# A two-layer hybrid decoder step: weight transposes, key-page loads, splits and evacuations put in another order

## The diff under test

It reorders four places.

1. Output stage: TensorE makes the transposes of tile t-1 after the second half of tile t for every t from 1; before, those of tiles 0 and 1 stood in the middle of later matmuls. VectorE makes the low half of tile t-1's transposes ahead of the mean and the normalized rows of tile t, not after them.
2. Spatial stage: the transposes of the spatial weights come after the third tile, not the second, and those of the sample weights together with them, not after the fifth tile; they use a bank of the gating. The copies and subtractions of these weights move with them.
3. The key pages of the sample sequences 0 and 1 are loaded in the branches stage, not in the spatial stage.
4. Merge stage: gates of piece 1 are loaded ahead of the first weights, and VectorE makes its first weight split ahead of the first sums, not after the second.

```diff
@@ -51,7 +51,7 @@
 
 WID = 3 * P + H
 PRE_BRANCH, PRE_MERGE, PRE_OUT = 4, 4, 4
-NK, NV, PRE_PAGES = 3, 2, 2
+NK, NV = 3, 2
 
 
 class Region:
@@ -491,6 +491,8 @@
             last.then_inc(y_ready, 1)
             if not normed:
                 continue
+            if t:
+                evac(t - 1)
             dve.wait_ge(ss_r, t + 1)
             if t >= 2:
                 dve.wait_ge(rs_r, t - 1)
@@ -501,8 +503,6 @@
                 dve.wait_ge(tr_r, t - 1)
             nc.vector.scalar_tensor_tensor(hn[0:n, t % 2, :], xt[0:n, t % NX, :], rs[0:n, t % 2:t % 2 + 1],
                                            gain[0:n, :], ALU.mult, ALU.mult).then_inc(hn_r, 1)
-            if t:
-                evac(t - 1)
         if normed:
             evac(NT - 1)
             dve.drain().then_inc(g.dve_through, 1)
@@ -539,19 +539,15 @@
                 pe.wait_ge(m_lo, t - FIRST + 1)
                 pe.wait_ge(y_ready, t - FIRST + 1)
                 for k in range(KT):
-                    if normed and t == FIRST and k == KT // 2:
-                        transposes(t - 2)
                     unit(t, 0, k, yps0[t % 4])
             if t >= 2:
                 pe.wait_ge(y_ready, t - 1)
             for k in range(KT):
                 if t == 0:
                     wait_split(pe, KT + k)
-                if normed and 2 <= t < FIRST and k == KT // 2:
-                    transposes(t - 2)
                 last = unit(t, 1, k, yps1[t % 2])
             last.then_inc(y_ps, 1)
-            if t >= FIRST and normed:
+            if t and normed:
                 transposes(t - 1)
         if normed:
             pe.wait_ge(aw_lo, KT)
@@ -1371,7 +1367,6 @@
     g.unit_banks = [wps[0], zps[1], zps[0]]
     value_taken, value_units = g.value_taken, g.value_units
     constants_done = g.sem("g", l)("zq")
-    k_in = [g.sem("g", l)(f"k{b}") for b in range(PRE_PAGES)]
     u_ready, u_used = g.sem("g", l)("z"), g.sem("g", l)("wu")
 
     w_in = [S(f"win{i}") for i in range(NST)]
@@ -1411,12 +1406,6 @@
                 sp.dma_start(g.lp[:, i, b * H:(b + 1) * H],
                              g.cache_logf[bass.ds(l, 1), bass.ds(at, 1), :, :]
                              .rearrange("a c p n -> (a c p) n")).then_inc(l_in, 16)
-        for b in range(PRE_PAGES):
-            for i in range(NPG):
-                at = sp.value_load(g.pages[0:1, NPG * b + i:NPG * b + i + 1], min_val=0, max_val=N_POOL - 1)
-                sp.dma_start(g.kpg[:, b, i, :],
-                             g.cache_k[bass.ds(l, 1), bass.ds(at, 1), :, :]
-                             .rearrange("a c p n -> (a c p) n")).then_inc(k_in[b], 16)
         for t in range(NT):
             if t == NT - 1:
                 sp.wait_ge(vb_r, NT)
@@ -1435,9 +1424,13 @@
         nc.scalar.activation(gvb[:, :], gvb[:, :], ACT.Copy, scale=0.5).then_inc(gvb_r, 1)
         for t in range(NT):
             n = ROWS[t]
-            if t == 5:
+            if t == 2:
+                for i in range(2):
+                    act.wait_ge(ws_ps, i + 1)
+                    nc.scalar.activation(w_hi_s[:, 4 * i:4 * i + 4, :],
+                                         wps[i][:, :].rearrange("p (g t) -> p g t", g=4), ACT.Copy).then_inc(ws_hi, 1)
                 act.wait_ge(wb_ps, 1)
-                nc.scalar.activation(wbT[:, :, :], wps[0][0:64, :].rearrange("p (g t) -> p g t", g=H),
+                nc.scalar.activation(wbT[:, :, :], gps[0][0:64, :].rearrange("p (g t) -> p g t", g=H),
                                      ACT.Copy).then_inc(wb_r, 1)
             z = zps[t % 2][0:n, :]
             act.wait_ge(z_ready, t + 1)
@@ -1453,11 +1446,6 @@
             if t:
                 act.wait_ge(ms_r, t)
             nc.scalar.activation(thv[0:n, :], g2[0:n, :], ACT.Square, scale=0.5, accum_out=ss[0:n, :]).then_inc(ss_r, 1)
-            if t == 0:
-                for i in range(2):
-                    act.wait_ge(ws_ps, i + 1)
-                    nc.scalar.activation(w_hi_s[:, 4 * i:4 * i + 4, :],
-                                         wps[i][:, :].rearrange("p (g t) -> p g t", g=4), ACT.Copy).then_inc(ws_hi, 1)
             if t < PT_:
                 act.wait_ge(vb_r, t + 1)
                 if t >= 2:
@@ -1526,7 +1514,6 @@
 
         link(nc.gpsimd.affine_select(out=ws[:, :, :], in_=ws[:, :, :], compare_op=ALU.is_ge, fill=0.0, base=0,
                                      pattern=[[0, H], [-1, P]], channel_multiplier=1))
-        pool.sem_inc(ws_m, 1)
         pool.wait_ge(cst2, 16 * DB)
         link(nc.gpsimd.affine_select(out=wb[:, :, :], in_=wb[:, :, :], compare_op=ALU.is_ge, fill=0.0, base=0,
                                      pattern=[[0, H], [-1, 64]], channel_multiplier=1))
@@ -1571,6 +1558,11 @@
         dve.wait_ge(gvb_r, 1)
         for t in range(NT):
             n = ROWS[t]
+            if t == 2:
+                for i in range(2):
+                    dve.wait_ge(ws_hi, i + 1)
+                    nc.vector.tensor_tensor(w_lo_s[:, 4 * i:4 * i + 4, :], wps[i][:, :].rearrange("p (g t) -> p g t", g=4),
+                                            w_hi_s[:, 4 * i:4 * i + 4, :].bitcast(F32), ALU.subtract).then_inc(ws_lo, 1)
             z = zps[t % 2][0:n, :]
             dve.wait_ge(sq_r, t + 1)
             nc.vector.scalar_tensor_tensor(sqv[0:n, :], sqv[0:n, :], 1.0 / GC, z, ALU.add, ALU.mult).then_inc(w3_r, 1)
@@ -1587,11 +1579,6 @@
             dve.wait_ge(rs_r, t + 1)
             nc.vector.scalar_tensor_tensor(g2[0:n, :] if t < PT_ else vs[:, :], g2[0:n, :], rs[0:n, 0:1],
                                            gvb[0:n, :], ALU.mult, ALU.mult).then_inc(vb_r, 1)
-            if t == 0:
-                for i in range(2):
-                    dve.wait_ge(ws_hi, i + 1)
-                    nc.vector.tensor_tensor(w_lo_s[:, 4 * i:4 * i + 4, :], wps[i][:, :].rearrange("p (g t) -> p g t", g=4),
-                                            w_hi_s[:, 4 * i:4 * i + 4, :].bitcast(F32), ALU.subtract).then_inc(ws_lo, 1)
             if t < PT_:
                 dve.wait_ge(vh_r, t + 1)
                 nc.vector.tensor_tensor(vl[:, t % 2, :], g2[:, :], vh[:, t % 2, :].bitcast(F32),
@@ -1608,11 +1595,8 @@
                 for k in range(4):
                     last = nc.tensor.transpose(wps[i][:, k * P:(k + 1) * P], ws[:, 4 * i + k, :], g.ident[:, :])
                 last.then_inc(ws_ps, 1)
-
-        def sample_weights():
-            pe.wait_ge(ws_m, 2)
             for k in range(H):
-                last = nc.tensor.transpose(wps[0][0:64, 64 * k:64 * k + 64], wb[:, k, :], g.ident[0:64, 0:64])
+                last = nc.tensor.transpose(gps[0][0:64, 64 * k:64 * k + 64], wb[:, k, :], g.ident[0:64, 0:64])
             last.then_inc(wb_ps, 1)
 
         def gating(t):
@@ -1622,6 +1606,7 @@
                 pe.wait_ge(vl_r, t + 1)
                 if t == 0:
                     pe.wait_ge(ws_lo, 2)
+                    pe.wait_ge(wb_r, 1)
                 for p in range(PAIRS):
                     cols = slice(p * P, (p + 1) * P)
                     last = three(nc, gps[2 * (t % 2) + p // 2][:, 256 * (p % 2):256 * (p % 2) + 256],
@@ -1629,7 +1614,6 @@
                                    w_hi_s[:, 2 * p:2 * p + 2, :], w_lo_s[:, 2 * p:2 * p + 2, :])], True, True)
             else:
                 pe.wait_ge(vb_r, NT)
-                pe.wait_ge(wb_r, 1)
                 for p in range(PAIRS):
                     last = nc.tensor.matmul(gps[2 * (t % 2)][:, P * p:P * p + P], vs[:, p * P:(p + 1) * P],
                                             wbT[:, 2 * p:2 * p + 2, :], start=True, stop=True)
@@ -1637,8 +1621,6 @@
 
         def first_piece(c):
             at, n = CHUNKS[c]
-            if c == 0:
-                pe.wait_ge(wb_r, 1)
             for k in range(KT):
                 kk = slice(k % 4 * P, k % 4 * P + P)
                 if c == 0 and k % 4 == 0:
@@ -1665,12 +1647,10 @@
                 last = three(nc, zps[t % 2][0:n, :],
                              [(g.h_hi[:, k, r], g.h_lo[:, k, r], hi, lo)], k == 0, k == KT - 1)
             last.then_inc(z_ready, 1)
-            if t == 1:
+            if t == 2:
                 spatial_weights()
             if t >= 2:
                 gating(t - 2)
-            if t == 4:
-                sample_weights()
         first_piece(0)
         gating(NT - 2)
         pe.wait_ge(g2_r, NT - 1)
@@ -1705,7 +1685,7 @@
         if i in (30, 33):
             plan.append(("W", 2 * (i // 3 + 2) + part))
 
-    for loads in ([], [], [("LV", 0)], [("D",), ("LV", 1), ("LK", 2)]):
+    for loads in ([("LK", 0)], [("LK", 1)], [("LV", 0)], [("D",), ("LV", 1), ("LK", 2)]):
         half()
         half()
         plan.extend(loads)
@@ -2192,6 +2172,7 @@
 
         all_through(sp, g)
         gates(0)
+        gates(1)
         for u in range(FIRST, LAST):
             wait_split(sp, u - NST)
             if u < NU:
@@ -2201,8 +2182,6 @@
                 k = u - NU
```

(7 more changed lines are left out.)

## What the kernel has to compute

```python
def sgu_prompt(vb, w_s, b_s):
    vc = vb.reshape(B, S // CHUNK, CHUNK, N_GROUPS_B, GROUP_DIM)
    w = w_s * jnp.tril(jnp.ones((CHUNK, CHUNK), w_s.dtype))
    s = jnp.einsum('gts,bnsgd->bntgd', w, vc) + b_s.T[None, None, :, :, None]
    return s.reshape(B, S, WIDTH_B)

def fox_sample(q, k, v, logf, ck, cv, cl, page_table):
    kp = ck[page_table].reshape(DB, -1, N_HEADS_A, HEAD_DIM)
    vp = cv[page_table].reshape(DB, -1, N_HEADS_A, HEAD_DIM)
...
    s_past = jnp.einsum('bqhd,bkhd->bhqk', q, kp).astype(jnp.float32) * scale
...
def merge_out(attn, s_sgu, u, gate_a, gate_b, g_a, g_b, w_pa, w_pb, w_o):
    a = attn.reshape(attn.shape[:-2] + (WIDTH_A,)) * jax.nn.silu(gate_a)
    b = u * s_sgu * jax.nn.silu(gate_b)
    m = jax.nn.sigmoid(g_a) * (a @ w_pa) + jax.nn.sigmoid(g_b) * (b @ w_pb)
    return m @ w_o

for l in range(DEPTH):
    hp = rms_norm(xp, norm_g[l])
...
    xp = xp + merge_out(attn, s_sgu, u, ga, gb, g_a, g_b, w_proj_a[l], w_proj_b[l], w_out[l])
```

## The kernel as it stood

| | |
|---|---|
| median of 3 runs | 1983.07 us (1979.31 to 1983.44) |
| the profiled execution | 1983.07 us, span 1981.4 us |
| busy PE / DVE / ACT / POOL | 96% / 49% / 34% / 26% |
| granted TensorE clock, mean | 0.994 of full speed |
| DMA | 178.39 MB, 90 GB/s |
| PE waits for ACT at_th L968 | 23.6 us, 14 times |
| PE waits for DVE in_hn L286 | 22.1 us, 8 times |
| PE waits for ACT br_kT L1947 | 2.3 us, 2 times, longest 2.0 us |
| PE waits for DVE sg_vl L1597 | 2.2 us, 2 times, longest 1.1 us |

### Profiler output for the unedited kernel

One profiled execution on the slowest core, in us unless ns is written; L12 is line 12 of the kernel. 1 busy time (PEld: TensorE's weight loads), 2 busy tenths in 40 slices (PEclk: granted clock), 3 DMA queues, 4 the chain that ended last, 5 costly groups with the idle time before them and its releaser, 6 DMA issues.

```text
span 1981.4 us, 30986 instructions
## 1 busy us (share of the span) xinstructions
PE 1905.3 (96%) x11188; PEld 1755.8 (89%) x11188; DVE 976.2 (49%) x2296; ACT 672.4 (34%) x1487; POOL 516.6 (26%) x525
## 2 busy tenths in 40 slices
PE   5999899999999999999999998999999999999998
PEld 4999898999988889998889998989998888999986
DVE  5555566554166334545445565655532643454431
ACT  5343444344243223113224344343442332221120
POOL 3622333333021112212135233333320211131110
PEclk9999999999999999999999999999999999999999
DMA  5241313123125223524324113131322253227141
GB/s 158 54 112 36 97 37 88 53 66 112 57 66 142 81 79 83 196 84 163 109 53 120 48 44 96 39 99 47 89 75 63 66 153 87 71 67 244 43 171 53
DMA packets 217803, 178.39 MB, mean 90 GB/s; under 512 B 50260, under 2 KB 191076, under 8 KB 217652
## 3 DMA queue, kind: packets, MB, share of 16 engines
q1 hardware_dynamic: 217652, 176.41, 30.6%
HBM read 131.65 MB, written 44.71 MB: 89 GB/s over the span
## 4 chain that ended last, share of the span: by engine, by line
PE 79%; DVE 8%; issue 5%; ACT 4%; DMA 2%; POOL 1%; SPq 0%; POOLq 0%; DVEq 0%; ACTq 0%
PE bank L76 22%; PE bank L78 21%; PE bank L77 21%; PE bank L1320 3%; PE bank L2103 2%; PE bank L2126 1%; PE bank L1334 1%; PE bank L1303 1%; PE bank L1333 1%; PE bank L1280 1%; PE bank L1305 1%; DVE at_prob L1200 1%; DVE sg_sT L1558 1%; PE bank L2091 1%; DVE sg_g L1588 1%
## 5 line engine op out<-in xcount | busy, mean ns | idle before, releaser
L76 PE MATMUL bank<-keep_hhi,at_fhi 128*128 128x384 f32 (+1 forms) x768 | 260.3, 339 | 20.4 <-ACT at_th L968 20.1
L78 PE MATMUL bank<-keep_hhi,at_flo 128*128 128x384 f32 (+1 forms) x768 | 254.0, 331 | 0.0
L77 PE MATMUL bank<-keep_hlo,at_fhi 128*128 128x384 f32 (+1 forms) x768 | 254.0, 331 | 0.0
L1014 ACT ACTIVATE at_prob<-at_prob,at_nmx 128x128 f32<-128x128 f32 (+7 forms) x128 | 99.5, 777 | 326.1 <-DVE at_nmx L1207 325.8
L76 PE MATMUL bank<-aw_whi,keep_hhi 128*128 128x384 f32 (+3 forms) x576 | 199.6, 347 | 5.4 <-ACT at_th L968 3.5
L76 PE MATMUL bank<-keep_hhi,bw_whi 128*128 128x384 f32 (+1 forms) x576 | 195.1, 339 | 2.7 <-DVE br_th L1991 2.7
L77 PE MATMUL bank<-aw_wlo,keep_hhi 128*128 128x384 f32 (+3 forms) x576 | 196.5, 341 | 0.0
L78 PE MATMUL bank<-aw_whi,keep_hlo 128*128 128x384 f32 (+3 forms) x576 | 196.1, 341 | 0.0
L77 PE MATMUL bank<-keep_hlo,bw_whi 128*128 128x384 f32 (+1 forms) x576 | 188.4, 327 | 0.0
L78 PE MATMUL bank<-keep_hhi,bw_wlo 128*128 128x384 f32 (+1 forms) x576 | 188.3, 327 | 0.0
L76 PEld LDWEIGHTS bank<-keep_hhi,at_fhi 128*128 128x128 f32 x768 | 146.8, 191 | 24.8 <-ACT at_th L968 23.3
(11 more groups left out here) (252 smaller groups left out, 4349.3 us busy)
## 6 DMA issues: line engine op xcount, KB each, us to landing
at_stage<-in_w_in SPq DMA_DIRECT2D x160, 128.0 KB, 2.4
mg_gate<-gates SPq DMA_DIRECT2D x32, 544.0 KB, 6.1
gates<-at_th SPq DMA_DIRECT2D x64, 192.0 KB, 2.3
br_stage<-in_w_in SPq DMA_DIRECT2D x40, 256.0 KB, 3.2
at_stage<-in_w_in SPq DMA_DIRECT2D x48, 192.0 KB, 2.5
at_decay<-ncum SPq DMA_DIRECT2D x16, 512.0 KB, 4.1
br_k<-in_cache_k SPq DMA_DIRECT2D x32, 256.0 KB, 3.0
br_v<-in_cache_v SPq DMA_DIRECT2D x32, 256.0 KB, 3.0
```

The source lines that it names most:

```text
L76: nc.tensor.matmul(out, sh, mh, start=start and i == 0, stop=False)
L77: nc.tensor.matmul(out, sh, ml, start=False, stop=False)
L78: last = nc.tensor.matmul(out, sl, mh, start=False, stop=stop and i == n - 1)
L1014: nc.scalar.activation(prob[:, blk(i):blk(i) + w], prob[:, blk(i):blk(i) + w], ACT.Exp, bias=nmx[:, si % 2:si % 2 + 1], accum_out=sm[:, si ...
```

## A guess before measuring

TensorE, busy 96% of the span, was taken as the bound: spatial 4.0 + branches 3.5 + output 2.4 + merge 0 = 9.9 us of loss, about 1993 us; predicted 1992.5 us, range 1986 to 1998, slower 0.83.

## Timing with the edit

Run time went up by 1.1%.

The changed kernel took 2002.47 us (2002.41 to 2005.46, 4 runs) against 1983.26 us of the kernel before: a ratio of 1.0107, interval 1.0094 to 1.012. By the ratio that is about 21 us slower; the two medians are 19.2 us apart. The forecast was 1992.5 us with a range to 1998. The direction was right, the size was half of what came.

A forecast was written before the change was run, and what follows sets the result against it.

The forecast's parts named there:

- 13.2 us of new waits: Spatial, branches, merge and output stages: new TensorE waits of 5.0, 5.8, 0 and 2.4 us, before waits taken back.
- took back 3.3 us: Spatial: about 0.5 us per layer; branches: the next key step gives back 2.0 us in one layer, 0.3 in the other.
- an added wait of TensorE goes straight into the end: Whole kernel: at the changed places TensorE waits for almost nothing, so each added wait lengthens the run by itself.
- forecast 4.0 us: Spatial stage, both layers: weight copies and subtractions stand between transposes and gating; 2.5 us new wait less about 0.5, twice.
- the 1 us that I took back: Spatial stage: about 0.5 us of each layer's new wait is regained from waits later in the stage.
- forecast 3.5: Branches stage, both layers: first key page lands 2.6 us late; 0.6 + 2.3 = 2.9 us, with late pages 3.5 us.
- The landing of 3.0 us: Branches stage: first key page follows the load at 620.33, two issues end about 621.8, landing 3.0 us later at 624.8.
- The 0.6 us added for late pages: Branches stage: "some more for pages that land late", raising 2.9 us to 3.5 us.
- 0 us forecast: Merge stage: weight split delays first sums some 7 us, but four pairs of banks hold 16 us of matmuls: 0 us.
- 2.4 us forecast: Output stage: TensorE loses about 1.2 us at two early tiles; later tiles take 12 us and hide it.
- The serial chain of VectorE: Output stage: VectorE's chain for a tile becomes serial, 7.7 us against TensorE's 6.5 us for a half tile with transposes.

## Looking back

### Why the prediction was right in direction and wrong in size

The forecast added up +9.9 us, all of it waits of TensorE (its last line, 1992.5 us, is half a microsecond under its own sum); the measured time rose by 21 us by the ratio (1.0107, interval 1.0094 to 1.012) and by 19.2 us by the medians. The main cause of the excess is that TensorE's granted clock fell from 2.4 to 1.2 GHz in or behind the longer new waits, so that TensorE worked at half speed for some microseconds after them. With matmuls of no use placed in the waits for the spatial weights and for the key pages, so that TensorE was not idle while the waits lasted as long as before, the kernel took 13.7 us more than the one before; without them, on the same chip, 24.6 us more. It did more work in less time.

**The sum of the waits was nearly right, partly by luck.** In the profile of the changed kernel with a span of 2000.6 us, the new waits are 6.9 us (spatial weights), 5.4 (key pages), 2.8 (merge sums) and 2.4 (normalized rows), 17.5 us in all; old waits of 6.7 us are gone. Net 10.8 us, against 9.9 us forecast. But the forecast had 13.2 us of new waits (5.0, 5.8, 0 and 2.4) and took back 3.3 us: the new waits were 4.3 us too small and the old ones that left 3.4 us too small, and the two misses nearly cancelled. The span grew by 19.2 us, so 8.4 us are not waits at these places. That profile is of the fastest of four runs. In the first profile of the changed kernel, 26.7 us longer than the one before, the same account gives 20.8 - 6.7 = 14.1 us of net waits and leaves 12.6 us. Waits at places that the change does not touch add up to some 2 us less in the one profile and 2 us more in the other, so the part that is not waits is known only roughly: about 8 to 12 us.

**The step that failed: "an added wait of TensorE goes straight into the end", one for one.** The forecast had no term for the speed of TensorE after the wait. In the changed kernel the mean granted clock from 540 to 640 us was 0.95 and from 1520 to 1640 us 0.96, where the kernel before had 1.00 in both: 0.05 x 100 / 0.5 + 0.04 x 120 / 0.5 = 19.6 us at the lower level, worked out from rounded means. Behind the wait of 3.4 us for the spatial weights the granted clock was 0.50 from 558 to 564 us, and three matmuls of 512 columns took 1.28 us from start to start instead of 0.70. The Trainium skill, page "TensorE: Matmul & The Clock Gate", section "Part 1: The HAM clock gate (the "warmup" mystery)", says that half rate is the default and that activity lifts it; the filled waits agree, with 1.00 in both stretches. The same page of the Trainium skill, section "Terms", puts the penalty at the throttled time times the missing share of the clock, which would be an estimate of 9.8 us by the Trainium skill. The traces gave 8.4 us. Part of a low stretch falls into the wait itself, where it slows nothing: in layer 0 the clock was already 0.68 from 557 to 558 us, while TensorE still waited.

**Which part pays by waits and which by clock.** With only the spatial weights moved the kernel lost 7.6 us, with net waits of 0.9 us, while its span grew by 6.4 us: most of it goes with the clock. There I had forecast 4.0 us, by 2.5 us of wait for each layer; it was 3.5 us, since ScalarE first had to finish the second value tile, and more old waits left than the 1 us that I took back (2.2 us for low halves of the value tile, 2.2 us at the gate chain, 1.6 us at the copied keys). With only the key pages moved it lost 7.3 us, 4.0 of them net waits, forecast 3.5. The landing of 3.0 us and the place of the issue, behind the third load of the spatial result, were as forecast; but the two issues ended 3.0 us after that load went out, not 1.5 us, and the waits were 3.4 and 2.9 us, not 2.6 us. The 0.6 us added for late pages made up for a part of that.

**The merge stage: 0 us forecast, 3.2 us measured alone.** The step compared a delay of VectorE's first sums of 7 us with 16 us of matmuls in four pairs of banks. But VectorE already used most of those 16 us, since it waited for the gates. The rows that follow are VectorE's. In the kernel before, TensorE's merge stage had begun at 807.9 us:

```profile
816.76 0.56 DVE L2257 SCALAR_TENSOR_TENSOR m_m<-mg_gate,bank 128x384 f32<-128x384 f32 x1 [6.70 <-DMA mg_gate<-gates]
817.23 0.55 DVE L2259 SCALAR_TENSOR_TENSOR mg_gate<-mg_gate,bank 128x384 f32<-128x384 f32 x1
817.88 0.56 DVE L2263 TENSOR_TENSOR m_m<-m_m,mg_gate 128x384 f32<-128x384 f32 x1
```

In the changed kernel it had begun at 814.1 us (the last row is TensorE's):

```profile
829.29 0.99 DVE L2219 TENSOR_TENSOR mw_wlo<-me_stage,mw_whi 128x512 fp32r<-128x512 f32 x1 [13.04 <-ACT mw_whi L2198]
830.21 0.54 DVE L2238 SCALAR_TENSOR_TENSOR m_m<-mg_gate,bank 128x384 f32<-128x384 f32 x1
830.67 0.54 DVE L2240 SCALAR_TENSOR_TENSOR mg_gate<-mg_gate,bank 128x384 f32<-128x384 f32 x1
831.31 0.56 DVE L2244 TENSOR_TENSOR m_m<-m_m,mg_gate 128x384 f32<-128x384 f32 x1
...
831.93 0.44 PE L76 MATMUL bank<-end_ahi,mw_whi 128*128 128x384 f32 x1 [1.53 <-DVE m_m L2244]
```

Before, the first sum was ready at 818.4 us, 10.5 us into the stage, which left some 6 us of the 16. The split ahead of it, which waits for weights that are loaded behind the gates, put it to 831.9 us, 17.8 us into the stage: 7.3 us later, and TensorE waited 1.53 us for the banks. The delay of 7 us was forecast rightly; the slack was taken as 16 us and was 6.

**The output stage: 2.4 us forecast, 3.2 us measured alone**, 2.4 to 3.1 us by waits in the profiles. The serial chain of VectorE, 7.7 us by the forecast and 7.38 us in the trace, against TensorE's 6.5 us, was right in mechanism and size. The clock stayed at its upper level.

**Parts do not multiply.** The four parts alone lost 7.6, 7.3, 3.2 and 3.2 us, together 21.3 us, the loss of the whole change within 2 or 3 us of noise in each.

Left open: the profile of the kernel with the waits filled is 11.9 us longer than before, of which remaining waits and the filling explain 5.2 + 52 x 0.233 - 6.6 = 10.7 us; of the last 1.2 us, 0.9 us stand in a longer wait in the attention stage (1.8 us against 0.9 us for the low halves of the keys, in code that is the same in both). Whether filling the merge stage's wait of 2.7 us, which also had a low-clock stretch in one profile, would gain anything was not tried.

### What to carry to other kernels

On a kernel whose TensorE is 96% busy, price a new wait of TensorE in two parts: the idle time itself, less the waits downstream that it absorbs, and the slow matmuls behind it if the granted clock falls there; here the second part was 8.4 of 19.2 us in one profile. Read slack as the time between the moment at which a result was ready before and the moment at which it is needed, not from the whole depth of the buffers. And put a transpose with its copies a whole tile ahead of its reader, even where TensorE could do it later for nothing.

### What the runs showed of the hardware

- Waits of 3.4 to 3.5 us for the spatial weights and of 2.4 to 3.5 us for the key pages had a stretch at 1.2 GHz in or behind them in every profile that held them, in both layers. Of the merge stage's waits one of 2.7 us had one (granted clock 0.91 from 820 to 840 us), those of 1.9 us and less there and in the output stage had none. The forecast had no term for this.
- Not each low stretch costs. In the attention stage of layer 0 the changed kernel had low stretches where the profile of the kernel before had 1.00 (granted clock 0.52 from 332 to 334 us and 0.54 from 407 to 409 us), and the spatial stage then started at 536.1 us against 536.2 us. Of 26 runs of the kernel before, the 10 with a mean clock of 0.992 or more had a median of 1982.45 us and the 16 with 0.989 or less 1982.67 us. In the attention stage TensorE waits for other engines anyway (23.6 us for ScalarE alone); that this is why the low clock is free there was not tested.
- Matmuls that nobody reads made a kernel faster: with 26 of them in each layer, it took 1996.25 us instead of 2006.41 us. It is still slower than the kernel before, which has no such waits.
